# Seams of the mixers re-ordered, one branch's heads laid over quarters of PSUM's partitions, tokens as the stationary operand of a small network

## The edit

The steps are moved or rewritten as follows.

- Start of the program: the first weight tile is loaded and rounded before the activations.
- First mixer: the products for lambda move from ahead of the first tile to tiles 10 to 12, the early gates from tile 2 to 3, and one more high half of the result stands ahead of the next weight tile's.
- Front of the second mixer: SyncE issues weight tiles up to `t0 + 5` before the network's own parameters. `hidden` takes the 128 block positions as the stationary operand (stride of 16 elements) and 256 columns of `w1` as the moving one: 16 matmuls where there were 32 of 124 columns; its result is then transposed (`turn_hid`). Evictions of tokens stand ahead of the next weight tile's high half, and `scale(2)` ahead of `shift(3)`.
- Seam to the third branch: the bias tables wait for less, the last `keep` and the waits for stored gates move into the copies of `p_hi`.
- Third branch: the output gate `og` is computed with features on partitions (24 matmuls of 512 columns a tile for 8 tiles, where 4 pairs of tiles had 96 of 256 columns each), after `v`. The scan's output puts head `h` on partitions `32 * h` to `32 * h + 31` and the chunk along the free axis; `within` becomes 16 matmuls of 32 stationary columns where there were 4 of 128. The 16 steps stand in four of five quarters instead of two of three. The norm's result is transposed before it is gated.

```diff
         @c.on.sync
         def _(sp):
+            c.w.load_to(sp, 0)
             for t in range(TT):
                 sp.dma_start(xin[:, t, :], x[0, t * P:(t + 1) * P, :]).then_inc(c.x_loaded.sem, 16)
             c.w.load_to(sp, SLOTS - 1)
...
         @c.on.scalar
         def _(act):
+            c.w.high_to(act, 0)
             act.wait_ge(c.gain_loaded.sem, 1)
...
-                if m in (0, 4):
-                    c.w.high_to(act, m // 4)
+                if m == 4:
+                    c.w.high_to(act, 1)
...
         def lambdas():
-            dve.tensor_scalar(m.nbias[:, :], p.bias[:, :], -1.0, None, ALU.mult).then_inc(s["bias_turned"].sem, 1)
             dve.tensor_tensor(m.prod[:, :, :], p.lam4[:, 0:4:2, :], p.lam4[:, 1:4:2, :], ALU.mult)
             dve.drain()
             dve.reduce_sum(m.dots[:, :], m.prod[:, :, :], AX).then_inc(s["dotted"].sem, 1)
...
         dve.wait_ge(*c.first_loaded.at(0))
-        lambdas()
+        dve.tensor_scalar(m.nbias[:, :], p.bias[:, :], -1.0, None, ALU.mult).then_inc(s["bias_turned"].sem, 1)
...
-            if d == 2:
+            if d == 3:
                 gates_early()
...
-            if d == 8:
+            if d == 10:
+                lambdas()
+            if d == 12:
                 dve.wait_ge(*s["dot_exped"].at(1))
...
+        y_high(3)
         w.high_to(act, t0 + N_TILES + 3)
-        for i in range(3, 8):
+        for i in range(4, 8):
             y_high(i)
...
         w.load_to(sp, t0 + 2)
         w.wait_used(sp, t0 - 1)
+        w.load_to(sp, t0 + 5)
         with nc.allow_non_contiguous_dma(reason="small positions, turned"):
...
         def hidden(i, part):
-            k, l0 = part // 2, part % 2 * 8
             if part == 0:
                 pe.wait_ge(*s["tapped"].at(i + 1))
                 pe.wait_ge(*s["w1_loaded"].at(32 * i + 32))
                 if i == 0:
                     pe.wait_ge(c.up_out.sem, ub)
-            for l in range(l0, l0 + 8):
-                src = n.base[:, i, :, :].rearrange("p g (n l) -> p g n l", l=STRIDE)[:, :, 0:N_CMP, l]
-                mm = pe.matmul(ps[:, HID + i, k * P:k * P + N_KV * N_CMP], n.w1[:, l, k * P:(k + 1) * P], src,
-                               start=(l == 0), stop=(l == STRIDE - 1))
+            for l in range(4 * part, 4 * part + 4):
+                src = n.base[:, i, :, :].rearrange("p g (n l) -> p (g n) l", l=STRIDE)[:, :, l]
+                mm = pe.matmul(ps[:, HID + i, 0:HIDDEN], src, n.w1[:, l, :], start=(l == 0), stop=(l == STRIDE - 1))
             if part == 3:
                 mm.then_inc(s["hidden"].sem, 1)
+        def turn_hid(i):
+            pe.wait_ge(*s["g_opened"].at(i + 1))
+            for k in range(2):
+                mm = pe.transpose(ps[:, HID + i, HIDDEN + k * P:HIDDEN + (k + 1) * P], hid_t[:, k * P:(k + 1) * P], c.ident[:, :])
+            mm.then_inc(s["k_turned"].sem, 1)
         def net(i):
             pe.wait_ge(*s["netted"].at(i + 1))
@@ -2422,8 +2437,10 @@
                     hidden(0, 2 * (d - 7) + q // 2)
                 if d in (12, 13) and q % 2:
                     hidden(1, 2 * (d - 12) + q // 2)
-                if (d, q) in ((11, 0), (15, 0)):
-                    net((d - 11) // 4)
+                if (d, q) in ((10, 0), (15, 0)):
+                    turn_hid((d - 10) // 5)
+                if (d, q) in ((11, 0), (16, 0)):
+                    net((d - 11) // 5)
...
-        def net(i):
+        def open_hid(i):
             act.wait_ge(*s["hidden"].at(i + 1))
             if i == 0:
                 act.wait_ge(*s["bias_taken"].at(1))
+            act.activation(hid_t[:, :], ps[:, HID + i, 0:HIDDEN], ACT.Gelu_apprx_tanh)\
+                .then_inc(s["g_opened"].sem, 1)
+        def net(i):
+            act.wait_ge(*s["k_turned"].at(i + 1))
             for k in range(2):
-                ins = act.activation(n.hid[:, i, k, :, 0:N_CMP], ps[:, HID + i, k * P:k * P + N_KV * N_CMP]
-                                     .rearrange("p (g n) -> p g n", n=N_CMP), ACT.Gelu_apprx_tanh)
+                at = HIDDEN + k * P
+                ins = act.activation(n.hid[:, i, k, :, 0:N_CMP], ps[:, HID + i, at:at + P]
+                                     .rearrange("p (g n) -> p g n", n=32)[:, :, 0:N_CMP], ACT.Copy)
             ins.then_inc(s["netted"].sem, 1)
...
         for d in range(len(FRONT_TILES)):
-            w.high_to(act, t0 + d + 3)
             if d == 5 or d == first_v + 2:
                 tokens(d - 1)
+            w.high_to(act, t0 + d + 3)
             if d in (9, 14):
...
@@ -2583,8 +2609,8 @@
             if d == first_v + 3:
                 shift(2)
                 scale(1)
+        scale(2)
         shift(3)
-        scale(2)
         scale(3)
...
         w.load_to(sp, t0 + SLOTS - 1)
-        sp.wait_ge(*s["c_shifted"].at(0))
+        sp.wait_ge(*s["c_outed"].at(0))
         tiles(0)
         tiles(1)
...
-            if k % PER == 3 and k > PER:
+            if k % PER == 3 and PER < k < STEPS - 1:
                 keep(k // PER - 1)
-        for x, total_of in zip(c.gates_stored, (N + 1, N - 1)):
...
+        act.wait_ge(s["d_outed"].sem, s["d_outed"].n)
+        for e in range(2):
+            ins = act.activation(n.q[64 * e:64 * e + 64, p, :], ps[64 * e:64 * e + 64, OUT + e, :], ACT.Copy)
+        ins.then_inc(s["kept"].sem, 1)
+        act.wait_ge(*kept_at)
...
-GLA_TILES = [("p", k, 0) for k in range(KD)] + [("og", i, half) for i in range(4) for half in range(2)] + \
-    [("v", i, half) for i in range(4) for half in range(2)] + [("m", k, 0) for k in range(KD)] + [("b", k, 0) for k in range(KD)]
+            "silued": 8, "zeroed": 1, "o_kept": 4, "updated": 8, "stepped": 16, "read": 16, "squared": 4, "rooted": 4, "y_made": 4,
+            "y_turned": 8, "f_gated": 8, "m_opened": 8}
+GLA_TILES = [("p", k, 0) for k in range(KD)] + [("v", i, half) for i in range(4) for half in range(2)] + \
+    [("og", k, 0) for k in range(KD)] + [("m", k, 0) for k in range(KD)] + [("b", k, 0) for k in range(KD)]
+GLA_ORDER = (0, 2, 4, 6, 1, 3, 5, 7)
...
-        if kind in ("og", "v"):
-            w.half(view, (GLA_OG if kind == "og" else GLA_V) + i * 2 * P, half)
+        if kind == "v":
+            w.half(view, GLA_V + i * 2 * P, half)
+        elif kind == "og":
+            w.column(view, GLA_OG + i * P)
...
-    def output(h):
-        return ps[:, O + h // 2, (h % 2) * G_DV:(h % 2 + 1) * G_DV]
+    def output(n, h):
+        return ps[32 * h:32 * h + 32, O + n // 2, (n % 2) * G_DV:(n % 2 + 1) * G_DV]
+    def by_head(x):
+        half, t = x // TT, x % TT
+        return ps[:, 2 + x % 6, :].rearrange("p (h q) -> p h q", q=P), m.og[:, half::2, t * P:(t + 1) * P]
...
                 pe.wait_ge(*s["masked"].at(4))
             else:
                 pe.wait_ge(*s["o_kept"].at(t))
-            for h in range(G_HEADS):
-                pe.matmul(output(h), m.att[:, t, h, :], m.v[:, t, h * G_DV:(h + 1) * G_DV], start=(h % 2 == 0), stop=False,
-                          skip_group_check=True)
+            for n in range(4):
+                for h in range(G_HEADS):
+                    pe.matmul(output(n, h), m.att[:, t, h, G_CHUNK * n:G_CHUNK * (n + 1)], m.v[:, t, h * G_DV:(h + 1) * G_DV],
+                              start=(n % 2 == 0), stop=False, skip_group_check=True)
         def read(j):
             pe.wait_ge(*(s["stepped"].at(j) if j else s["zeroed"].at(1)))
-            b = G_CHUNK * (j % 4)
             for h in range(G_HEADS):
-                mm = pe.matmul(output(h)[b:b + 32, :], m.q[:, h, j * G_CHUNK:(j + 1) * G_CHUNK], m.state[j % 3][:, h, :],
+                mm = pe.matmul(output(j % 4, h), m.q[:, h, j * G_CHUNK:(j + 1) * G_CHUNK], m.state[j % 3][:, h, :],
                                start=False, stop=True, skip_group_check=True)
             mm.then_inc(s["read"].sem, 1)
...
-        def turn_y(n):
-            if n == 0:
+        def turn_y(x):
+            half, t = x // TT, x % TT
+            if x == 0:
                 pe.wait_ge(*s["y_made"].at(4))
-            if n >= 6:
-                pe.wait_ge(c.s_low.sem, lb + KD + n - 5)
-            for t in range(TT):
-                mm = pe.transpose(ps[:, 2 + n % 6, t * P:(t + 1) * P], m.og[:, t, n * P:(n + 1) * P], c.ident[:, :])
+            if x >= 6:
+                pe.wait_ge(*s["f_gated"].at(x - 5))
+            bank = ps[:, 2 + x % 6, :].rearrange("p (h c q) -> p c h q", h=G_HEADS, c=4)
+            for n in range(4):
+                at = n * G_DV + half * P
+                mm = pe.transpose(bank[:, n, :, :], m.v[:, t, at:at + P], c.ident[:, :])
             mm.then_inc(s["y_turned"].sem, 1)
...
         for d in range(len(GLA_TILES)):
             for q in range(4):
-                if (d, q) == (first["b"], 0):
-                    turn_y(6)
-                    turn_y(7)
                 dense(d, q)
...
-                if d == first["b"] - 1 and q >= 1:
-                    turn_y(2 * q - 2)
-                    turn_y(2 * q - 1)
```

(125 more changed lines are left out.)

31 lines of the change are left out of this document (14 added, 17 removed).

## The computation

```python
# first kind, twice
x = x + 0.5 * swiglu_ffn(rms_norm(x, g1), w_gate, w_up, w_down)
x = x + hybrid_mixer(rms_norm(x, g2), ...)      # mLSTM, SSD and differential attention, then @ w_out
x = x + 0.5 * swiglu_ffn(rms_norm(x, g3), ...)
# in hybrid_mixer
lam = exp(sum(lf[0] * lf[1])) - exp(sum(lf[2] * lf[3])) + lam_init

# second kind, once
y_a = rglru_mixer(lru_x, lru_g, ...)
y_b = nsa_mixer(nsa_q, nsa_kv, nsa_gate, ...)   # compressed, selected and window attention
y_c = gla_mixer(gla_q, gla_k, gla_v, gla_og, gla_lr, ...)
merged = gates[0] * (y_a @ w_branch[0]) + gates[1] * (y_b @ w_branch[1]) + gates[2] * (y_c @ w_branch[2])

# compress_blocks, for k and for v: 31 blocks of 32 tokens for each of 4 kv heads
return gelu(blocks.reshape(B, G, n_cmp, 32 * 64) @ w1) @ w2    # w1: 2048 x 256

# gla_mixer: 4 heads, keys of 128, values of 256, chunks of 32 tokens
att = where(causal, einsum("nbhcd,nbhsd->nbhcs", q_t, k_t), 0)
o_intra = einsum("nbhcs,nbhse->nbhce", att, vh)
def step(state, xs):                             # 16 chunks, one after another
    o = einsum("bhcd,bhde->bhce", q_c, state)
    state = state * dec_c[..., None] + einsum("bhcd,bhce->bhde", ke_c, v_c)
    return state, o
o = rms_norm_2(o_intra + o_inter, norm_g)        # over the 256 values of a head
return o * silu(og)
```

## Where the time went without the edit

| what | value |
| --- | --- |
| median of 3 runs | 3402.93 us (3400.81 to 3407.43) |
| profiled execution, its own time | 3405.91 us |
| its span | 3404.2 us |
| PE busy | 3325.5 us, 98% |
| PEld, DVE, ACT, POOL busy | 80%, 35%, 37%, 41% |
| share of PE on the chain that ended last | 85% |
| DMA, mean over the span | 90 GB/s |
| granted clock, 2280 to 2300 us | 0.50 |
| granted clock, 2300 to 2388 us | 0.97 |
| granted clock, 2440 to 2673 us | 1.00 |

### Profiler output for the unedited kernel

The page is one execution under the profiler, slowest core; times in us unless marked ns, Lnnn a source line. Parts: engine busy times, 40 slices in busy tenths (PEclk is TensorE's granted clock), DMA queues, the critical chain, the costliest instruction groups (busy, mean ns, idle before and its releaser), DMA issues.

```text
span 3404.2 us, 41487 instructions
## 1 busy us (share of the span) xinstructions
PE 3325.5 (98%) x16979; PEld 2727.7 (80%) x16979; DVE 1181.0 (35%) x2045; ACT 1244.7 (37%) x1873; POOL 1381.1 (41%) x614
## 2 busy tenths in 40 slices
PE   8999999999999999999999999999999999999998
PEld 6888787888888888788888887788766797768887
DVE  3220566322203220565322108722455333532211
ACT  4332445433214332445533214511356452343322
POOL 5444432454445444432444445632211332334443
PEclk9999999999999999999999999989999999999999
DMA  5333321233333332321233333355232531223331
GB/s 133 100 95 97 87 69 44 75 99 99 96 96 93 99 99 95 80 70 50 68 105 99 98 94 93 87 120 120 75 88 73 143 81 44 79 76 93 99 105 69
DMA packets 461337, 305.54 MB, mean 90 GB/s; under 512 B 68024, under 2 KB 432936, under 8 KB 461148
## 3 DMA queue, kind: packets, MB, share of 16 engines
q1 hardware_dynamic: 460328, 302.84, 31.7%
q10 hardware_dynamic: 820, 0.04, 0.0%
HBM read 296.20 MB, written 6.64 MB: 89 GB/s over the span
## 4 chain that ended last, share of the span: by engine, by line
PE 85%; DVE 9%; ACT 2%; DVEq 1%; issue 1%; DMA 1%; SPq 0%; ACTq 0%; POOL 0%
PE ps L526 37%; PE ps L544 14%; PE ps L2997 4%; PE ps L1243 4%; PE ps L897 3%; PE ps L2979 3%; PE ps L2710 3%; PE ps L1443 2%; PE ps L2371 2%; DVE h_lo L388 1%; PE ps L1326 1%; PE ps L2055 1%; PE ps L2754 1%; PE ps L2722 1%; PE ps L2732 1%
## 5 line engine op out<-in xcount | busy, mean ns | idle before, releaser
L179 POOL TENSOR_TENSOR w_lo<-w_raw,w_hi 128x1024 fp32r<-128x1024 f32 x518 | 1277.1, 2468 | 1959.7 <-ACT w_hi L171 1959.1
L171 ACT ACTIVATE w_hi<-w_raw 128x1024 fp32r<-128x1024 f32 x518 | 543.4, 1054 | 1066.0 <-PE ps L526 376.6
L526 PE MATMUL ps<-h_hi,w_hi 128*128 128x512 f32 x1952 | 771.8, 395 | 10.1 <-DVE merged L2182 5.5
L526 PE MATMUL ps<-h_hi,w_lo 128*128 128x512 f32 x1952 | 760.6, 390 | 0.0
L526 PE MATMUL ps<-h_lo,w_hi 128*128 128x512 f32 x1952 | 760.5, 390 | 0.0
L526 PEld LDWEIGHTS ps<-h_hi,w_hi 128*128 128x128 f32 x1952 | 366.9, 188 | 97.5 <-DVE h_lo L388 10.9
L526 PEld LDWEIGHTS ps<-h_lo,w_hi 128*128 128x128 f32 x1952 | 367.1, 188 | 80.0 <-issue 4.9
L526 PEld LDWEIGHTS ps<-h_hi,w_lo 128*128 128x128 f32 x1952 | 367.0, 188 | 76.9
L544 PE MATMUL ps<-a_hi,w_hi 128*128 128x512 f32 x640 | 249.0, 389 | 0.0
L544 PE MATMUL ps<-a_lo,w_hi 128*128 128x512 f32 x640 | 249.0, 389 | 0.0
L544 PE MATMUL ps<-a_hi,w_lo 128*128 128x512 f32 x640 | 249.0, 389 | 0.0
(11 more groups left out here) (498 smaller groups left out, 5425.4 us busy)
## 6 DMA issues: line engine op xcount, KB each, us to landing
w_raw<-in_w_in_dram SPq DMA_DIRECT2D x128, 512.0 KB, 4.0
w_raw<-in_ffn_w_gate_dram SPq DMA_DIRECT2D x88, 512.0 KB, 3.8
w_raw<-in_ffn_w_up_dram SPq DMA_DIRECT2D x88, 512.0 KB, 3.9
w_raw<-in_ffn_w_down_dram SPq DMA_DIRECT2D x88, 512.0 KB, 3.4
w_raw<-in_w_ffn_in_dram SPq DMA_DIRECT2D x44, 512.0 KB, 3.8
w_raw<-in_w_out_dram SPq DMA_DIRECT2D x24, 512.0 KB, 3.4
w_raw<-in_w_ffn_out_dram SPq DMA_DIRECT2D x22, 512.0 KB, 3.3
w_raw<-in_w_branch_dram SPq DMA_DIRECT2D x16, 512.0 KB, 3.6
```

Of the source, the lines that this page charges most:

```text
L171: act.activation(self.hi[:, s, :, :], self.raw[:, s, :, :], ACT.Copy).then_inc(self.halved[s], 1)
L179: pool.tensor_tensor(self.lo[:, s, :, :], self.raw[:, s, :, :], self.hi[:, s, :, :].bitcast(F32), ALU.subtract)\
L526: mm = pe.matmul(out, w, (c.h_hi, c.h_lo)[low][:, k, :], start=(k == 0 and i == 0), stop=(k == KD - 1 and i == 2))
```

## A guess before measuring

TensorE, busy 98% of the span, was taken to bound the kernel; 12 + 3 + 15 - 3 + 15 + 6 - 2 = 46, with small gains at the start 48, gave 3403 - 48 = 3355 us, range 3338 to 3377.

## Measured

Faster: a run takes 1.6% less time than it did.

The kernel after takes 3350.09 us, the median of 5 runs (3347.68 to 3353.06); the kernel before takes 3402.93 us (3400.81 to 3407.43), also the median of 5. The ratio is 0.9839, with a 95% interval from 0.9828 to 0.9849: 53 us less.

A forecast was written before the change was run, and what follows sets the result against it.

The forecast's parts named there:

- the step on the clock: Gate tile, second mixer's front: without the 4.4 us wait it may run at the upper clock, 10 us less; 60%, counted 6.
- The reads: Third branch's scan: 16 reads of 1.84 us spread over four column groups overlap, 0.9 us each, 15 us less.
- `within`: Third branch's scan: four times the instructions add 3 us.
- new waits in the denser scan: Third branch's scan: a state step must fit one shorter quarter, so some new waits cost 2 us.
- The network: Compressing network: 64 instructions of 256 columns replace 128 of 124; 27.2 us become 14.4, transposes add 1, 12 us less.
- The output gate: Third branch's gate: 384 matmuls at 123.5 ns become 192 of 512 columns at 236 or 227 ns, 3 us less.
- The waits: TensorE's waits for the gate's weight tile, `p_lo`, `v_slc`, `e` and part of the first mixers' go: about 15 us.
- 2 us more at the start: Start of the program: small gains that raise the summed gain from 46 to 48 us.

## Review

### Why the prediction was right, and where it was not

The forecast was 3355 us, from 3338 to 3377, and the kernel takes 3350.09 us. The time came out nearly as forecast, but the step on the clock was wrong, one of the waits moved, and the terms for the reads and for `within` were mis-sized.

**The main cause** is work taken from TensorE, which is busy 98% of the span before and after: its busy time fell by 38.8 us and its idle time by 17.0. The largest single piece is the reads of the scan in the third branch: the same 128 instructions of 256 columns took 30.6 us when the four heads of a chunk wrote the same group of 32 output partitions, and take 10.2 us with one group for each head. With the third branch as before and everything else as after, the kernel took 3371.68 us, a span 23.4 us longer than the changed kernel's (19 us by the ratio), and a read took 1.84 us in place of 0.57. The two others are the moved steps (with all of them put back the kernel took 3372.92 us, 21 us by the ratio) and the network (as before, it cost 11 us by the ratio and 12.9 us by the stage). By the ratios the three add up to 0.0150 of 0.0161, within their intervals.

**The reads** were forecast at 0.9 us each, 15 us less in all; in the chain they went from 1.84 to 0.57 us, 20.3 us less. The step was right and the term mis-sized: I took the overlap of `update`, which alternates between two groups of rows, as the measure for four groups of columns. Two groups gave `update` 120 ns an instruction, four give the reads 0.57 / 8 = 71 ns.

**`within`** was to cost 3 us more for its fourfold instructions. It takes 1.86 us where it took 1.73, so its four pieces cost 0.5 us more: 58 ns an instruction against 216. The loop order pays for that: with the heads in the outer loop, so that four matmuls in a row share a group, it took 4.52 us and the kernel 3362.11 us. The 2 us set aside for new waits in the denser scan were not needed; no step of the scan is among TensorE's waits after.

**The network** was forecast at 12 us less and gave 12.9 in its stage. The pace forecast for 256 columns (225 ns an instruction) was 220 measured: a stationary operand read with a stride of 16 elements was about as fast as a contiguous one (216 ns, `within` before the change), while the moving operand with that stride had cost 212 ns for 124 columns. Instructions of the same kind with 128 contiguous moving columns (the scores of the third branch) take 0.89 us for eight, 111 ns each. That the stride is the reason is a comparison of two lines, not an experiment.

**The output gate** was forecast at 3 us less. The third branch gave 23.8 us in all; taking 20.3 for the reads from it leaves 3.5 for the gate and everything else there, so this fits, though no run had the gate by itself. One reading in that term was loose: 192 matmuls in 45.39 us are 236 ns each, which gives 2 us; the 227 ns named beside it is not in that row.

**The waits** were forecast at 15 us and 2 us more at the start, 17 in all. The stages show 1.6 at the start, 3.7 in the first mixers, 4.4 ahead of the gate tile, 4.1 behind the network and 1.8 at the third branch: 15.6 us. The total fits, the seam to the third branch does not: the wait of 3.7 us for `p_lo` fell to 0.7, but one of 2.6 us for the gates loaded from HBM came in its place, because the product started 33.4 us earlier and the loads of its other operand only 30.5.

**The clock** is the step that failed. The prediction read the fall of the granted clock to 0.50 (1.2 of 2.4 GHz) at the gate tile as a consequence of the wait of 4.4 us ahead of it, and gave 60% to 10 us less without the wait. For the kernel before that reading was right: the clock went to 0.50 inside the wait, before the tile's first matmul. What failed is the step from there to a tile at the upper level once the wait is gone: 6 us were counted and 3.7 came. The wait went and the clock fell all the same, with TensorE never idle in that stretch: the tile's matmuls of 48 columns start at 111 ns each and go to 213 ns 3.6 us into the tile. Only that first stretch was gained, 20.68 us became 17.00. With the tile placed two tiles later the fall came with it, while dense tiles under 365 GB/s of loads stayed at 1.00; so with no wait the tile itself brings it, and not the loads or the moment. Its 48-column matmuls are what sets it apart from the tiles around it, but no run changed that number. The wait only made it earlier: with the moved steps put back TensorE waited 2.9 us, the clock fell 1.6 us into the tile, and the tile took 19.25 us. Weaving the tile's quarters with quarters of 512 columns did not prevent the fall (3352.13 us, no gain). What would, was not tried.

The Trainium skill, page "TensorE: Matmul & The Clock Gate", section "What's actually happening", has the lower clock as the default state that activity releases. In the kernel before, the fall inside the idle stretch agrees with it. In the kernel after, TensorE had matmuls in flight all through the gate tile (3.00 of 3.00 us from 2273 us on) and the clock still went to 0.50, so matmuls in flight were not enough here to keep it up.

The step that failed was covered by the ones that came out larger: in the profiled executions reads and `within` gave 8 us more than forecast, the scan's waits 2, and the clock 2 less than the 6 that were counted. Their spans lie 55.8 us apart, the medians 52.8, against 48 forecast.

### What to carry to other kernels

Where the stationary operand has 32 columns, give neighbours in the queue different groups of output partitions: sixteen small steps went from 1.84 to 0.57 us with no instruction fewer, and the loop order alone made 1.86 or 4.52 us of the same 32 instructions. Try an operand that must be read with a stride on the stationary side: here the network took 1.76 us a part in place of 3.40, though that the stride made the difference was not isolated. In a kernel with one full engine, order the other engines' steps by which of them that engine waits for next, and look where the wait goes: one operand's lateness may have hidden another's.

### What the runs showed of the hardware

- The granted clock can fall to 0.50 with no gap in TensorE's work: it did so 3 to 5 us into 96 matmuls of 48 columns, at two places in the program, and in another run in which a fifth of the instructions had 512 columns. It also fell in a wait, a little over 2 us after TensorE's last matmul, while a wait of 2.9 us in another run left it at 1.00.
- In the order that alternates groups of 32 columns, 32 plain fp32 instructions of 256 columns took 1.86 us, nearly as short as the 8 instructions of 128 output columns that did the same work (1.73 us in the run with the old branch).
- One plain fp32 instruction keeps its latency of 382 to 391 ns whether 1 or 4 groups are at work, so its mean duration in the groups by line does not show the overlap; the busy time of the line (30.6 against 10.2 us) and the length of a piece in the chain do.
